# Hybrid attention and pooling block on 8 cores: earlier condition broadcast and key projection, a separate query root, modulation sums placed behind attention

## The chip, the cores and the metric

The kernel runs on one Trainium2 chip, on all 8 of its cores. The time is device time in microseconds of the slowest core, from one execution to the next; the median of a few executions is the figure that is compared. All times within an execution are counted from the start of the core's own span.

## What is computed

One transformer block on 1024 tokens of width 1024, batch 1, in float32. A condition vector c gives, through one large matrix, six modulation vectors (shift, scale and gate for each of two sub-layers). The first sub-layer is latent attention on 4 heads with a chunk-causal mask, beside a pooling mixer; the second is a SwiGLU feed-forward layer of width 2816.

```python
mod = (silu(c) @ w_ada + b_ada)               # 1024 x 6144
sh1, sc1, gt1, sh2, sc2, gt2 = split(mod, 6)
h = rmsnorm(x, g_mix) * (1 + sc1) + sh1
proj = h @ w_in                               # cq 256, ckv 128, kr 64, pooling input 512
c_q, c_kv = rmsnorm(cq, g_q), rmsnorm(ckv, g_kv)
q = c_q @ w_uq                                # 4 x (128 nope + 64 rope)
q_lat = q_nope @ w_uk                         # scores = q_lat.c_kv + rope(q_r).rope(kr)
o = softmax(scores * scale, mask) @ c_kv @ w_uv
x = x + gt1 * (concat([o, pool(proj[..., 448:])]) @ w_o)
h = rmsnorm(x, g_ffn) * (1 + sc2) + sh2
x = x + gt2 * ((silu(h @ w_gate) * (h @ w_up)) @ w_down)
return rmsnorm(x, g_final)
```

## The kernel before

Each core owns 128 tokens (one tile of queries) and computes keys and latents of all 1024 tokens itself, so there is no exchange between cores. The core's own tile is the second in its order; 16 tokens before it (the halo) are needed for the pooling windows. Every engine has its program written out by hand, and each instruction waits for semaphores; the order of the lines is the order on the engine.

All large weights come through one ring, RING, of 9 slots of 1 MB, filled by the sync queue in a fixed order, the list STREAM: scale of the first norm (pieces 0 to 3), shift (4 to 7), scale of the second norm SC2 (8 to 11), gate GT1 (12 to 15), two pieces of w_o, shift SH2 (18 to 21), gate GT2 (22 to 25), then 22 feed-forward pieces (gu) and 11 of the down projection. Piece i may only be issued when piece i - 9 has been used (`piece`, L290). Piece 16 stands behind waits for the pooling projections (u_done, L324 to L328) and for the latent queries (ql_done, L333). The pooling weights WPI come in two transfers, issued once the token squares are summed (L318, L319).

The modulation vectors are made in two ways. SC1, SH1 and GT2 are products on TensorE with 32 columns at a time (`scale_sums`, `sums`). SC2, GT1 and SH2 are sums on VectorE (`mod_sums`, L737): 24 tiles of 128x1024, 8 of each vector, two tiles to a ring piece. A tile of SC2 or SH2 is multiplied with CB and accumulated into a column; CB is silu(c) broadcast over the partitions, made by two TensorE matmuls from a diagonal matrix CDIAG (L1022) and copied by ScalarE (L472). A tile of GT1 is added to SUMG, which ScalarE and GpSimd then split into GATEHI (L563) and GATELO (L429). After these GpSimd splits the final gain (GAINHI, GAINLO, L434 and L435), in its program's order.

Order around the change:

- TensorE projects keys and latents of all tokens while x arrives in four parts (`project`, L985, with the scaled weights WKVS). Then come the token norms, the shift sums (`sums(0, q)`), `shift_columns`, the broadcast matmuls (L1022), the rest of `project(3, ...)`, the query projection (L1031), the shift of the keys (SHPART, L1034), `pool_inputs` 0 to 2 (L1044), the transposes of x (L1053), of the normed query latent CQ (L1057), `pool_inputs(3)`, rope and nope queries (L1063, L1068), key transposes, latent queries (L1079), and the scores of head 0.
- VectorE scales HT (the core's own rows), makes CDIAG (L726), adds the shift (L728), multiplies and reduces it over the weights (L729, L730), adds it to the latents TMO (L735), runs two modulation sums, takes one reciprocal root over nine columns, eight for the keys' latents and one for the queries (L765 on, `inverse_root`), makes CKV (L769), runs four sums, rotates the queries (L777), one sum, and subtracts the low parts that fp32r products need (L785 to L794).
- ScalarE squares the query and key latents in one run (L481, L484), then waits for the root, and makes CQ (L486) and CQT (L489).
- In the attention part, VectorE takes the row maxima (`row_max`), sums and copies (`inverse_sum`, `turned`, `latent_out`) of four heads. Between them stand 1, 2, 3, 3 and 2 modulation sums, and 6 after the last head; then SH2C and G2 (L851 to L853), the gated residual (L860, L861: GATED and X, x1 for short), and the norm of the second sub-layer.
- The output projection (L1187) takes w_o in four pieces and the pooled outputs. GT2's sums and the transposes of XN follow, and then the feed-forward layer (`first_gate_up` L1250, `gate_up` L1234, down L1284), in which each weight is split in two fp32r halves by GpSimd, ScalarE and VectorE.

## Time and profile before

| | us |
|---|---|
| median of 3 runs (lowest, highest) | 260.37 (258.74, 260.52) |
| the profiled execution | 258.86 |
| its span on the slowest core, core 4 | 257.1 |
| spans of all cores | 253.1 to 257.1 |
| busy TensorE / VectorE / ScalarE / GpSimd (core 4) | 228.5 / 207.9 / 86.0 / 103.6 |

The mean granted clock of TensorE is between 0.841 and 0.878 of full speed on the eight cores. DMA read 73.78 MB. Busy time is an average over stages: what a change in one stage is worth is read from which wait ends last there. A row of the chain gives the start, the duration and the work that the end of the execution depends on; a row of a timeline gives the same for an engine's instructions, and in brackets how long the engine stood idle before it and what released it.

### The profile page before, as it was taken

The page shows a single profiled execution, that of the slowest core. Times are in us where ns is not written, and L with a number is a line of the kernel's source. Part 1 is how long each engine was busy: PE and PEld are TensorE (multiplying, and loading weights), DVE is VectorE, ACT ScalarE, POOL GpSimd, SP SyncE. Part 2 cuts the span into 40 slices and gives each one's busy share as a digit, 9 for nine tenths or more (in the row PEclk, how much of TensorE's full clock was granted, in tenths as well). Part 3 has the DMA queues.
Part 4 walks back from the last instruction along what each step waited for, and adds up shares of the span by engine and source line. Part 5 has one row for each costly group of instructions (what it writes and reads, how often), then busy time and mean ns, then how long its engine had stood idle before and what let it go on. Part 6 is the DMA issues. An engine that isn't in the chain of part 4 may idle for free.

```text
span 257.1 us, 3120 instructions; the slowest of 8 cores (253.1 to 257.1 us)
## 1 busy us (share of the span) xinstructions
PE 228.5 (89%) x1120; PEld 178.8 (70%) x1120; DVE 207.9 (81%) x287; ACT 86.0 (33%) x161; POOL 103.6 (40%) x99
## 2 busy tenths in 40 slices
PE   6779999699589998799959999999999999999970
PEld 6558887369578777744424867788888888888850
DVE  0573776494999899999489999989999999999923
ACT  2024330044147442310219652333333334333011
POOL 4000000005906880046330964355556565555421
PEclk9799999769979999998876888888888888888886
DMA  5999999999999999999999999999999999980002
GB/s 124 302 323 343 345 334 348 334 334 356 335 343 322 306 325 345 330 356 331 327 308 256 364 277 263 363 263 356 335 310 367 330 321 354 309 265 10 0 1 82
DMA packets 17312, 74.52 MB, mean 290 GB/s; under 512 B 2312, under 2 KB 2440, under 8 KB 12816
## 3 DMA queue, kind: packets, MB, share of 16 engines
q1 hardware_dynamic: 17296, 74.31, 88.6%
q8 instruction: 9, 0.15, 0.2%
q14 instruction: 7, 0.06, 0.1%
HBM read 73.78 MB, written 0.52 MB: 289 GB/s over the span
## 4 chain that ended last, share of the span: by engine, by line
PE 57%; DMA 19%; DVE 15%; SPq 3%; ACT 2%; issue 2%; DVEq 0%
PE PS L1234 25%; PE PS L1284 13%; DMA XT<-in_x_t 10%; DMA RING<-in_stream 9%; PE PS L1187 6%; DVE SUMG L750 4%; PE PS L1250 3%; DVE RING L756 2%; DVE NEGM L800 1%; PE PS L1044 1%; PE PS L943 1%; PE PS L961 1%; PE PS L1259 1%; SPq L294 1%; DVE PT L813 1%
## 5 line engine op out<-in xcount | busy, mean ns | idle before, releaser
L874 DVE TENSOR_TENSOR RINGLO<-RING,RINGHI 128x1024 fp32r<-128x1024 f32 (+1 forms) x74 | 95.6, 1344 | 0.0
L439 POOL TENSOR_SCALAR RINGHI<-RING 128x1024 fp32r<-128x1024 f32 (+1 forms) x38 | 64.2, 1706 | 55.7 <-PE PS L1234 28.2
L573 ACT ACTIVATE RINGHI<-RING 128x1024 fp32r<-128x1024 f32 (+1 forms) x36 | 32.4, 960 | 11.2 <-PE PS L1284 11.2
L1234 PE MATMUL PS<-RINGLO,H2THI 128*128 128x512 f32 x80 | 35.9, 449 | 0.0
L1234 PE MATMUL PS<-RINGHI,H2THI 128*128 128x512 f32 x80 | 34.6, 433 | 0.0
L1234 PE MATMUL PS<-RINGHI,H2TLO 128*128 128x512 f32 x80 | 34.6, 433 | 0.0
L756 DVE SCALAR_TENSOR_TENSOR RING<-RING,CB 128x1024 f32<-128x1024 f32 x16 | 25.0, 1609 | 0.4 <-DMA RING<-in_stream 0.4
L991 PE MATMUL PS<-WKVS,XT 128*128 128x192 f32 x128 | 23.5, 336 | 1.1 <-DMA XT<-in_x_t 1.1
L991 PEld LDWEIGHTS PS<-WKVS,XT 128*128 128x128 f32 x128 | 21.4, 195 | 3.5 <-issue 2.3
L372 POOL MEMSET SUMG<- 128x1024 f32 x1 | 1.0, 959 | 52.8 <-PE PS L991 52.8
L1234 PEld LDWEIGHTS PS<-RINGLO,H2THI 128*128 128x128 f32 x80 | 17.5, 218 | 3.9 <-DVE RINGLO L874 0.4
L1234 PEld LDWEIGHTS PS<-RINGHI,H2TLO 128*128 128x128 f32 x80 | 17.4, 218 | 3.6
L1234 PEld LDWEIGHTS PS<-RINGHI,H2THI 128*128 128x128 f32 x80 | 17.5, 219 | 3.5 <-issue 0.3
L1284 PE MATMUL PS<-RINGLO,ATHI 128*128 128x512 f32 x44 | 19.2, 437 | 0.0
L1284 PE MATMUL PS<-RINGHI,ATLO 128*128 128x512 f32 x44 | 19.0, 433 | 0.0
L1284 PE MATMUL PS<-RINGHI,ATHI 128*128 128x512 f32 x44 | 19.0, 433 | 0.0
L593 ACT ACTIVATE SG<-PS 128x256 f32<-128x256 f32 x11 | 4.2, 383 | 43.3 <-PE PS L1234 41.8
L943 PE MATMUL PS<-RING,CREP 128*32 128x512 f32 x64 | 9.6, 726 | 1.7 <-DMA RING<-in_stream 1.7
L1284 PEld LDWEIGHTS PS<-RINGHI,ATLO 128*128 128x128 f32 x44 | 9.6, 218 | 2.0
L1284 PEld LDWEIGHTS PS<-RINGHI,ATHI 128*128 128x128 f32 x44 | 9.6, 218 | 1.9
L1284 PEld LDWEIGHTS PS<-RINGLO,ATHI 128*128 128x128 f32 x44 | 9.6, 218 | 1.9
L460 ACT ACTIVATE XSQ<-XT 128x2048 f32<-128x2048 f32 x4 | 7.6, 1910 | 9.1 <-DMA XT<-in_x_t 9.1
(236 smaller groups left out, 377.4 us busy)
## 6 DMA issues: line engine op xcount, KB each, us to landing
RING<-in_stream SPq DMA_DIRECT2D x58, 512.0 KB, 15.0
RING<-in_stream SPq DMA_DIRECT2D x26, 1024.0 KB, 22.9
XT<-in_x_t SPq DMA_DIRECT2D x4, 1024.0 KB, 19.7
RING<-in_stream SPq DMA_DIRECT2D x16, 256.0 KB, 10.6
WPI<-in_w_pin SPq DMA_DIRECT2D x2, 1024.0 KB, 18.4
WO<-in_w_o SPq DMA_DIRECT2D x2, 1024.0 KB, 15.2
...
```

The costliest lines, as they stand in the source:

```text
L439: make_hi(pool, n, lambda hi, raw: pool.tensor_scalar(hi, raw, 1.0, 0.0, ALU.mult, ALU.add).then_inc(S["w_pool"], 1))
L460: act.activation(XSQ[:, q % 2], XT[:, q], ACT.Square).then_inc(S["squared"], 1)
L573: make_hi(act, n, lambda hi, raw: act.activation(hi, raw, ACT.Copy).then_inc(S["w_act"], 1))
L750: then(dve.scalar_tensor_tensor(SUMG[:], tile, CS[:, k:k + 1], SUMG[:], ALU.mult, ALU.add))
L756: ins = dve.scalar_tensor_tensor(tile, tile, 1.0, CB[:], ALU.mult, ALU.mult, accum_out=CSUM[:, int(m == SH2), k:k + 1])
L874: dve.tensor_tensor(RINGLO[:, slot, cols], RING[:, slot, cols], RINGHI[:, n % HI_SLOTS, cols].bitcast(F32), ALU.subtract).then_inc(S["w_lo ...
L943: ins = pe.matmul(PS[32 * g:32 * g + 32, SUM_BANK[i], :], CREP[:, 2 * q + par, :], w[:, par, half(hf)], start=(q == 0), stop=(q == 3), til ...
L991: ins = pe.matmul(PS[:, t // 2, (t % 2) * KV:(t % 2 + 1) * KV], XT[:, q, a, tok(t)], WKVS[:, 2 * q + a], start=(q == 0 and a == 0 and t % ...
L1187: ins = pe.matmul(PS[:, hf, :], Y[:, 2 * q + a], w[:, a, half(hf)], start=(z == 0 and a == 0), stop=(z == 3 and a == 1))
L1234: ins = pe.matmul(PS[:, GU_BANK[j % 3], :], H2T[a][:, 4 * kh + k], w[b][:, k], start=(kh == 0 and k == 0 and z == 0), stop=(kh == 1 and k ...
L1250: ins = pe.matmul(PS[:, GU_BANK[0], :], H2T[a][:, 4 * kh + k], w[b][:, k], start=(kh == 0 and k == 0 and z == 0), stop=(kh == 1 and k == 3 ...
L1284: ins = pe.matmul(PS[:, hf, :], AT[x_][:, f], w[y_][:, b % 4], start=(f == 0 and z == 0), stop=(f == FT - 1 and z == 2))
```

## The change

Four things are changed; the semaphores kvq_ss and rskq_ready are replaced by q_ss, kv_ss, rsq_ready and rskv_ready.

1. CDIAG is VectorE's first instruction; the two broadcast matmuls stand where ten warm-up matmuls (`keep_busy(10)`) stood, and ScalarE copies CB ahead of the second small eviction EV.
2. On TensorE the whole of the last key projection comes ahead of the shift sums, and the transposes of x come behind `shift_columns`. The eviction of the shift sums stands behind the key copies on ScalarE. The reduce over the shift becomes three additions.
3. The queries have a root of their own, ahead of the shift copy. `pool_inputs` are spread as 0 and 1, CQ transposes, 2, queries, 3. The squares of the latents stand behind CQT on ScalarE; QN stands ahead of the second pooling copy.
4. The 24 modulation sums of VectorE are split as 3 (behind the query rotation), 1, 2, 2, 2, 1 between the heads, and 13 after the last, in place of 2, 4, 1, then 1, 2, 3, 3, 2, and 6.

The diff, with unchanged lines and the renamed semaphores left out:

```diff
...
+            if q == 1:
+                act.wait_ge(S["cb_done"], 1)
+                for hf in range(2):
+                    act.activation(CB[:, half(hf)], PS[:, CB_BANK[hf], :], ACT.Copy).then_inc(S["cb_ready"], 1)
             act.activation(EV[:, (q % 2) * 2 * P:(q % 2 + 1) * 2 * P], PS[:, SC_BANK[q], 0:2 * P], ACT.Copy).then_inc(S["sc_ev"], 1)
...
-        act.wait_ge(*used("ada", 4 * SH1 + 3))
-        act.wait_ge(S["sc_sel"], 4)
-        act.activation(EV[:], PS[:, SUM_BANK[0], :], ACT.Copy).then_inc(S["ev_ready"], 1)
...
             act.activation(TMO[:, t], ...)
+        act.wait_ge(*used("ada", 4 * SH1 + 3))
+        act.wait_ge(S["sc_sel"], 4)
+        act.activation(EV[:], PS[:, SUM_BANK[0], :], ACT.Copy).then_inc(S["ev_ready"], 1)
...
-        act.wait_ge(S["latents_ready"], 1)
-        for t in range(NT):
-            act.activation(CKV[:, t], TMO[:, t, 0:LAT], ACT.Square, accum_out=SSKQ[:, t:t + 1]).then_inc(S["kvq_ss"], 1)
-        act.wait_ge(S["rskq_ready"], 1)
+        act.wait_ge(S["rsq_ready"], 1)
...
         ins.then_inc(S["cqt_ready"], 1)
+        act.wait_ge(S["latents_ready"], 1)
+        for t in range(NT):
+            act.activation(CKV[:, t], TMO[:, t, 0:LAT], ACT.Square, accum_out=SSKQ[:, t:t + 1]).then_inc(S["kv_ss"], 1)
...
         pool_in_out(0)
+        act.wait_ge(S["qn_done"], 1)
+        act.activation(QN[:].rearrange("p h n -> p (h n)"), PS[:, 5, :], ACT.Copy).then_inc(S["qn_ready"], 1)
         pool_in_out(1)
...
+        dve.tensor_tensor(CDIAG[:], across(IDENT[:], KT, P), over(CS[:], KT, P), ALU.mult).then_inc(S["cdiag_ready"], 1)
         dve.wait_ge(S["angles_in"], 32)
...
         then(dve.tensor_tensor(SHP[:], WKV[:], over(SHC[:], KT, KV), ALU.mult))
-        dve.tensor_reduce(SHPART[:], SHP[:].rearrange("p k n -> p n k"), AX.X, ALU.add).then_inc(S["shp_ready"], 1)
+        then(dve.tensor_tensor(SHP[:, 0:4], SHP[:, 0:4], SHP[:, 4:8], ALU.add))
+        then(dve.tensor_tensor(SHP[:, 0:2], SHP[:, 0:2], SHP[:, 2:4], ALU.add))
+        dve.tensor_tensor(SHPART[:], SHP[:, 0], SHP[:, 1], ALU.add).then_inc(S["shp_ready"], 1)
+
+        dve.wait_ge(S["q_ss"], 1)
+        then(dve.tensor_scalar(NV[:, 0, NT:], SSKQ[:, NT:], 1.0 / QR, EPS, ALU.mult, ALU.add))
+        inverse_root(RSKQ[:, NT:], (NV[:, 0, NT:], NV[:, 1, NT:]))
+        dve.sem_inc(S["rsq_ready"], 1)
         dve.wait_ge(S["shift_done"], 1)
...
-        mod_sums(2)
-        dve.wait_ge(S["kvq_ss"], NT + 1)
...
-        inverse_root(RSKQ[:], (NV[:, 0], NV[:, 1]))
+        dve.wait_ge(S["kv_ss"], NT)
+        then(dve.tensor_scalar(NV[:, 0, 0:NT], SSKQ[:, 0:NT], 1.0 / LAT, EPS, ALU.mult, ALU.add))
+        inverse_root(RSKQ[:, 0:NT], (NV[:, 0, 0:NT], NV[:, 1, 0:NT]))
...
-        mod_sums(4)
...
-        mod_sums(1)
+        mod_sums(3)
...
         turned(1)
-        mod_sums(3)
+        mod_sums(2)
...
         inverse_sum(3)
-        mod_sums(3)
+        mod_sums(2)
...
         turned(3)
-        mod_sums(2)
+        mod_sums(1)
         latent_out(3)
-        mod_sums(6)
+        mod_sums(13)
...
         scale_columns(0)
-        keep_busy(10)
+        pe.wait_ge(S["cdiag_ready"], 1)
+        for hf in range(2):
+            ins = pe.matmul(PS[:, CB_BANK[hf], :], ONES[:], CDIAG[:, 4 * hf:4 * hf + 4], start=True, stop=True)
+        ins.then_inc(S["cb_done"], 1)
...
-        project(3, range(3, 5))
+        project(3, range(3, NT))
         for q in range(4):
             sums(0, q)
         shift_columns()
...
-        project(3, range(5, NT))
+        pe.wait_ge(S["k_out"], NT)
+        for k in range(KT):
+            ins = pe.transpose(PS[:, k // 4, tok(k % 4)], XT[:, k // 2, k % 2, tok(1)], IDENT[:])
+        ins.then_inc(S["x_T"], 1)
...
-        for g in range(3):
+        for g in range(2):
             pool_inputs(g)
...
         ins.then_inc(S["cq_T"], 1)
-        pool_inputs(3)
+        pool_inputs(2)
         pe.wait_ge(S["cqt_ready"], 1)
...
         ins.then_inc(S["qn_done"], 1)
+        pool_inputs(3)
         pe.wait_ge(S["krot_ready"], 1)
...
         pe.wait_ge(S["kv_ready"], 1)
+        pe.wait_ge(S["u_out"], 2)
...
```

## Rows read from the trace of the kernel before

**Rows 1.** The page: its first line, and the DMA share in 40 slices.
```profile
span 257.1 us, 3120 instructions; the slowest of 8 cores (253.1 to 257.1 us)
...
DMA  5999999999999999999999999999999999980002
```

**Rows 2.** Chain that ended last, in order of time: start us, us, what.
```profile
40.28 22.74 DMA RING<-in_stream
...
71.45 0.48 ACT CQ L486
...
130.41 0.17 DVE NV L864
...
131.91 0.17 DVE NV L653
...
138.11 6.52 PE PS L1250 x24
```

**Rows 3.** Timeline of VectorE, 90 to 140: start, us, instruction, [idle before <-releaser].
```profile
95.49 4.03 DVE L750 SCALAR_TENSOR_TENSOR SUMG<-RING,CS,SUMG 128x1024 f32<-128x1024 f32 x3
...
110.16 0.35 DVE L821 SCALAR_TENSOR_TENSOR OL<-PS,CC,RB 128x128 f32<-128x128 f32 x1
...
111.56 1.22 DVE L756 SCALAR_TENSOR_TENSOR RING<-RING,CB 128x1024 f32<-128x1024 f32 x1
...
112.71 3.36 DVE L756 SCALAR_TENSOR_TENSOR RING<-RING,CB 128x1024 f32<-128x1024 f32 x1
...
116.00 2.04 DVE L756 SCALAR_TENSOR_TENSOR RING<-RING,CB 128x1024 f32<-128x1024 f32 x1
...
117.97 3.35 DVE L756 SCALAR_TENSOR_TENSOR RING<-RING,CB 128x1024 f32<-128x1024 f32 x1
...
122.79 0.17 DVE L853 SCALAR_TENSOR_TENSOR G<-G,CC 128x8 f32<-128x8 f32 x1
...
126.08 0.69 DVE L860 TENSOR_TENSOR GATED<-PS,GT 128x512 f32<-128x512 f32 x1 [3.13 <-PE PS L1187]
...
128.86 0.69 DVE L861 TENSOR_TENSOR X<-X,GATED 128x512 f32<-128x512 f32 x1
```

**Rows 4.** Timeline of GpSimd, the same stretch.
```profile
112.46 2.53 POOL L429 TENSOR_TENSOR GATELO<-SUMG,GATEHI 128x1024 fp32r<-128x1024 f32 x1 [15.54 <-ACT GATEHI L563]
...
117.05 3.19 POOL L435 TENSOR_TENSOR GAINLO<-GROW,GAINHI 1x1024 fp32r<-1x1024 f32 x1
```

**Rows 5.** Timeline of all engines, 40 to 60.
```profile
47.53 1.06 PE L943 MATMUL PS<-RING,CREP 128*32 128x512 f32 x8 [1.75 <-DMA RING<-in_stream]
...
51.04 3.76 PE L1022 MATMUL PS<-CDIAG,ONES 128*128 128x512 f32 x4
...
52.69 1.75 DVE L729 TENSOR_TENSOR SHP<-WKV,SHC 128x1536 f32<-128x1536 f32 x1
...
54.48 2.83 DVE L730 TENSOR_REDUCE SHPART<-SHP 128x192 f32<-128x1536 f32 x1
...
57.07 3.19 PE L1031 MATMUL PS<-WQ,HT 128*128 128x256 f32 x14
```

**Rows 6.** Timeline of all engines, 60 to 67.
```profile
60.85 6.04 PE L1044 MATMUL PS<-HT,WPI 128*128 128x144 f32 x48
...
61.45 1.23 DVE L735 TENSOR_TENSOR TMO<-TMO,SHIFT 128x1024 f32<-128x1024 f32 x1
...
66.48 0.69 DVE L765 TENSOR_SCALAR NV<-SSKQ 128x8 f32<-128x8 f32 x1
```

**Rows 7.** WPI: time from issue to landing; and TensorE of core 2 there.
```profile
DMA to landing us min/median/max: 16.8/18.4/19.9
...
58.26 5.17 PE L1044 MATMUL PS<-HT,WPI 128*128 128x144 f32 x40 [0.87 <-DMA WPI<-in_w_pin]
```

**Rows 8.** Window 49 to 56: length, busy (count) PE PEld DVE ACT POOL, PEclk, DMA, GB/s.
```profile
49.00:56.00 7.00, 6.69 (x18) 4.63 (x19) 4.72 (x4) 1.42 (x4) 0.00 (x0) 0.52 0.99 333
```

**Rows 9.** Core 0's timeline of VectorE: the first gated product.
```profile
128.76 0.69 DVE L860 TENSOR_TENSOR GATED<-PS,GT 128x512 f32<-128x512 f32 x1 [4.00 <-PE PS L1187]
```

More of the change, by code:

```diff
@@ L220, in hybrid_block @@
         ev_ready gate_sums sel_done mod_ready gate_done gate_out sc_ev sc_sel sc_read wkvs_ready squared xs_ready ss_done rs_ready k_done k_out
-        ht_ready shp_ready cdiag_ready cb_done cb_ready shift_done shift_ready kv_ready krot_ready q_done kvq_ss rskq_ready latents_ready cq_ready cq_T cqt_ready u_done u_out pooled
+        ht_ready shp_ready cdiag_ready cb_done cb_ready shift_done shift_ready kv_ready krot_ready q_done q_ss kv_ss rsq_ready rskv_ready latents_ready cq_ready cq_T cqt_ready u_done u_out pooled
         kvT kvt_ready krT krh_ready qn_done qn_ready qr_done qrn_ready ql_done ql_ready qr_T qrh_ready mask_ready score_copy score_lo
@@ L464, in _ @@
                 act.activation(SQUART[:], ANG[:], ACT.Sin, scale=0.25).then_inc(S["sin_ready"], 1)
-        act.wait_ge(*used("ada", 4 * SH1 + 3))
-        act.wait_ge(S["sc_sel"], 4)
-        act.activation(EV[:], PS[:, SUM_BANK[0], :], ACT.Copy).then_inc(S["ev_ready"], 1)
-        act.wait_ge(S["cb_done"], 1)
-        for hf in range(2):
-            act.activation(CB[:, half(hf)], PS[:, CB_BANK[hf], :], ACT.Copy).then_inc(S["cb_ready"], 1)
         act.wait_ge(S["rs_ready"], 1)
@@ L660, in first_shift @@
             then(dve.tensor_tensor(SHC[:].rearrange("p (h j) -> p h j", h=2), sums, bias.rearrange("p (h j) -> p h j", h=2), ALU.add))
+        dve.wait_ge(S["act_silu"], 1)
+        dve.wait_ge(S["pool_const"], 1)
+        dve.tensor_tensor(CDIAG[:], across(IDENT[:], KT, P), over(CS[:], KT, P), ALU.mult).then_inc(S["cdiag_ready"], 1)
         dve.wait_ge(S["angles_in"], 32)
@@ L721, in _ @@
         then(dve.tensor_tensor(HT[:], HT[:], across(NEWT[:, 2, NT:], KT, OWNW), ALU.mult))
-        dve.wait_ge(S["act_silu"], 1)
-        dve.wait_ge(S["pool_const"], 1)
-        dve.tensor_tensor(CDIAG[:], across(IDENT[:], KT, P), over(CS[:], KT, P), ALU.mult).then_inc(S["cdiag_ready"], 1)
         first_shift()
@@ L760, in mod_sums @@
             tiles += n
-        mod_sums(2)
-        dve.wait_ge(S["kvq_ss"], NT + 1)
-        dve.tensor_scalar(NV[:, 0, 0:NT], SSKQ[:, 0:NT], 1.0 / LAT, EPS, ALU.mult, ALU.add)
-        then(dve.tensor_scalar(NV[:, 0, NT:], SSKQ[:, NT:], 1.0 / QR, EPS, ALU.mult, ALU.add))
-        inverse_root(RSKQ[:], (NV[:, 0], NV[:, 1]))
-        dve.sem_inc(S["rskq_ready"], 1)
+        dve.wait_ge(S["kv_ss"], NT)
+        then(dve.tensor_scalar(NV[:, 0, 0:NT], SSKQ[:, 0:NT], 1.0 / LAT, EPS, ALU.mult, ALU.add))
+        inverse_root(RSKQ[:, 0:NT], (NV[:, 0, 0:NT], NV[:, 1, 0:NT]))
+        dve.sem_inc(S["rskv_ready"], 1)
+        dve.wait_ge(S["rskv_ready"], 1)
         dve.tensor_tensor(CKV[:], TMO[:, :, 0:LAT], over(RSKQ[:, 0:NT], NT, LAT), ALU.mult).then_inc(S["kv_ready"], 1)
-        mod_sums(4)
         dve.wait_ge(S["qr_done"], 1)
@@ L1002, in _ @@
         scale_columns(0)
-        keep_busy(10)
+        pe.wait_ge(S["cdiag_ready"], 1)
+        for hf in range(2):
+            ins = pe.matmul(PS[:, CB_BANK[hf], :], ONES[:], CDIAG[:, 4 * hf:4 * hf + 4], start=True, stop=True)
+        ins.then_inc(S["cb_done"], 1)
         for q in range(3):
             project(q, range(0, 3))
+            if q == 1:
+                pe.wait_ge(S["cb_ready"], 2)
             scale_sums(q + 1)
@@ L1019, in _ @@
         shift_columns()
-        pe.wait_ge(S["cdiag_ready"], 1)
-        for hf in range(2):
-            ins = pe.matmul(PS[:, CB_BANK[hf], :], ONES[:], CDIAG[:, 4 * hf:4 * hf + 4], start=True, stop=True)
-        ins.then_inc(S["cb_done"], 1)
-        project(3, range(5, NT))
+        pe.wait_ge(S["k_out"], NT)
+        for k in range(KT):
+            ins = pe.transpose(PS[:, k // 4, tok(k % 4)], XT[:, k // 2, k % 2, tok(1)], IDENT[:])
+        ins.then_inc(S["x_T"], 1)
         pe.wait_ge(S["ht_ready"], 1)
-        pe.wait_ge(S["cb_ready"], 2)
         pe.wait_ge(S["q_in"], 16)
@@ L1036, in pool_inputs @@
         def pool_inputs(g):
-            if g == 0:
-                pe.wait_ge(S["k_out"], NT)
-            if g == 2:
-                pe.wait_ge(S["ht_ready"], 1)
             for k in range(KT):
@@ L1047, in pool_inputs @@
                 ins.then_inc(S["u_done"], 1)
-        for g in range(3):
+        for g in range(2):
             pool_inputs(g)
-        for k in range(KT):
-            ins = pe.transpose(PS[:, k // 4, tok(k % 4)], XT[:, k // 2, k % 2, tok(1)], IDENT[:])
-        ins.then_inc(S["x_T"], 1)
         pe.wait_ge(S["cq_ready"], 1)
```

4 lines of the change are left out of this document (1 added, 3 removed).

## The prediction

> **What bounds the kernel now.** I read the page first, then the chain that ended last in order of time, then the timelines of VectorE, GpSimd and TensorE around the change. The page [rows 1] says that the DMA engines are busy at 9 tenths or more from the second slice to the 35th and nearly idle after. The chain [rows 2] says more. It is a transfer until 63.0 us (40.28 + 22.74), then VectorE's first scale sums (L756) and the joint root until 71.45, then queries, attention, output projection, and from 138.11 the feed-forward matmuls without a gap. From there to the end it is TensorE at a steady pace, so the change is worth what it moves this start, one for one, as long as the weights are there. They should be: the DMA engines never run empty before it.
>
> Between attention and 138.11 lies the place that decides. VectorE leaves the last head at 110.5 (OL, 110.16 + 0.35) and works through the last six of the 24 sums; a sum alone takes 1.15 us (next start, 112.71, less 111.56), but three of those beside GpSimd take 3.36, 2.04 and 3.35 [rows 3], while GpSimd splits the gates and the final gain [rows 4]. It ends at 122.96, and then waits 3.13 us for TensorE's output projection until 126.08. So VectorE has 3.1 us to spare there, and not more. On core 0 the wait is 4.00 us [rows 9]. The x1 rows end at 129.55 (128.86 + 0.69).
>
> **The change, part by part** (times on core 4, the slowest).
>
> (a) Condition broadcast early. CDIAG (as large as a sum, 1.2 us) goes ahead of the position work of VectorE, which only starts at 8.53 for want of the frequencies: hidden. The two broadcast matmuls take the place of ten warm-up matmuls. They took 3.76 us at half clock, 51.04 to 54.8 [rows 5, 8]; at full clock it is half that. They run ahead of the first tokens, which arrive at about 15.5: hidden. ScalarE's two copies (1.1 us together) delay one small eviction ahead of tokens that land at 22.6: nothing. Taken away: 3.8 us of TensorE at 51.
>
> (b) Key projection ahead of the shift sums. The six late matmuls run while the last shift piece is still in transfer; that piece lets TensorE start at 47.53 [rows 5]. Ten matmuls from 41.5 end at 45.0, three pieces of sums then end at 47.8, the last at 48.8: 0.2 us later than now. ScalarE's eight key copies start at 45.2 and end at 47.8, before the sums are there. Eight transposes of x (1.0 us) go behind the shift columns, in the gap in which VectorE makes HT (until 52.8 to 53.0). The query matmuls therefore start at 53.0 instead of 57.07. They take 3.2 us (57.07 to 60.3) and end at 56.3: 4.1 us sooner.
>
> (c) Shift column. The reduce of 2.83 us [rows 5] becomes three adds of 768, 384 and 192 elements. The product row gives 1.75 us for 1536; by halves, with the fixed part, 0.93 + 0.52 + 0.33 = 1.8 us. Saved 1.0 us, end about 56.5.
>
> (d) Own root for the queries. The nine-column root now goes from 66.48 to 71.4: 4.9 us, because several of its tiny instructions last 0.6 to 0.7 (the L765 row [rows 6]) beside GpSimd's rotation of the keys. A one-column root took 1.67 us (130.41 to 132.08 [rows 2]). After the square (0.4, done 56.7) the query root ends at 58.4, then the shift copy, and the addition of 1.23 us [rows 6] ends at 60.1 instead of 62.7. CQ could be made at 58.5 instead of 71.45. This is where the 13 us seem to be won.
>
> (e) They are not, because TensorE is held next. pool_inputs(0) stands ahead of the CQ transposes and needs both halves of WPI. The second half is issued at 39.73 and lands 19.9 us later [rows 7], at 59.6. On core 2, which comes there earlier, the trace already shows this wait (the row that starts at 58.26 [rows 7]). Of the 32 weight-pass matmuls of groups 0 and 1, 24 remain then; at 6.04/48 = 0.126 us each [rows 6] they end at 62.7. CQ is transposed by 63.1, CQT by 63.8. Only then does ScalarE, in its order, square the latents (2.45 us: 66.3). The key root with GpSimd finished (its rotation starts 2.8 us sooner and has VectorE idle beside it: done about 65) costs about 1.9 us instead of 4.9, by the one-column row and one more product in each weighing. So the key scale is ready at 68.3 and CKV at 69.6, against 72.7. If GpSimd still holds it up, up to 3.0 us are lost again; I take 1.9 because the rotation is over.
>
> Here is a rule to weigh. The 0.6 to 0.7 us beside 0.15 for the same sizes are what [rows 2, 6] show, and a sum grows from 1.15 to 3.36 while GATELO runs [rows 3, 4]. The Trainium skill, "SBUF — State Buffer", section "Who interferes with whom", says that a VectorE instruction with two SBUF inputs and a GpSimd instruction that reads SBUF take an exclusive lock for a whole instruction. By that rule the key root costs its bare 1.9 us only where GpSimd is silent, and the trace agrees; with GpSimd still rotating it would be 4.9.
>
> (f) VectorE's order after this. Query rotation 1.4 us (71.1); three sums 3.5 (74.6) instead of the 2 + 4 + 1 that stood in this stretch; low parts 4.1 (78.7); one sum; row_max(0) at 79.8 instead of 85.16. Gained here: 5.4 us. VectorE idles from 60.1 to 66.3 in it, where two sums stood before.
>
> (g) Attention. The gaps hold 2, 3, 3, 2 sums now and 2, 2, 2, 1 after: between 4.0 us (three sums at 4.03/3 = 1.34, as the three in the row at 95.49 [rows 3]) and 1.3 us (all but one hidden). TensorE's score, turn and value matmuls take over parts of it; stepping through with its durations gives 2.6. So the last head is out at 110.5 - 5.4 - 2.6 = 102.5, 8.0 us sooner.
>
> (h) Thirteen sums behind attention in place of six. Five gate sums at 1.34 are 6.7, eight at 1.15 are 9.2. GpSimd's three splits again fall among them, since they wait for the gate sums: the excess is 3.36 + 2.04 + 3.35 - 3 x 1.15 = 5.3 us [rows 3]. With 0.5 for the last small ones VectorE is ready at 102.5 + 6.7 + 9.2 + 5.3 + 0.5 = 124.2. TensorE's output projection, 15.6 us for the first half (110.5 to 126.08), is ready at 118.1, so it now waits 6 us for VectorE, where VectorE waited 3.1 for it. Two products and two additions take 3.5 us as now (129.55 - 126.08), though both halves are there: I allow one GpSimd lock. x1 ends at 127.6 to 127.9 instead of 129.55. The gate split is ready at 113, one us before TensorE wants it.
>
> Past x1 nothing is changed: 8.6 us to the feed-forward, then its pace. The sync queue passes its pooling and query waits 6 to 8 us sooner; it is behind sums at three slots later, but the weights still queue on full DMA engines (slot of the last shift piece free at about 123.7, now 122.4). So nothing is won or lost there.
>
> Sum: -5.4 - 2.6 + (13 sums less 6: 6.7 + 2.3 = 9.0, of which 3.1 was spare, so 5.9) = -2.1; with the rounding in (h) -1.7 to -2.0. The profiled execution took 258.86 us (span 257.1), which gives 257.0. The median of the runs shown, 260.37, is 1.5 above that execution, and would give 258.5. I say 258.0, between them.
>
> **Rivals.** (A) The full eight us arrive: about 250. It needs sums that keep up with the projection; against it stand 21.6 us of VectorE work after the last head against 15.6 of TensorE. 3 in 100. (B) TensorE isn't held by WPI or VectorE loses less to GpSimd: WPI landing at 57 gives 1.8 more, and a missed split another 1 to 2; 3 to 4.5 us gained, 254.5 to 256.5. For it speaks that cores like core 0 have 4.00 us of spare, one more than core 4. 30 in 100. (C) TensorE's clock: it was 0.52 from 49 to 56 [rows 8], that is mostly 1.2 GHz, after it had idled at 46 to 47.5. Now it is busy through that stretch, but idles up to 2 us before 59.6. If it falls there, 24 pool matmuls cost 3 us more and all behind them, and the gain is gone: 259 to 260.4. 20 in 100. (D) Slower: half clock from 49 through the query and pool matmuls. Queries then take 3.3 us more and are still hidden by WPI, the 32 pool matmuls take 8 instead of 3 after 59.6, and the CQ transposes come at 68. That is 5 us against a gain of 2, some 261.5 to 263. It decides from the point at which CQ is transposed later than about 65. Against it: in [rows 8] the clock rose again by 56 under steady work. 8 in 100. (E) GpSimd's pooling chain, 6 to 8 us earlier, falls on the sums and low parts of (f) and (g): an instruction held up for another's length loses 0.5 to 1.2 us (the tiny ones of [rows 6] lost 0.5, a sum beside the gain split 0.9 [rows 3]), three of them 1.5 to 3, so 258.5 to 260. 9 in 100. This is the exclusive lock of the Trainium skill, "SBUF — State Buffer", "Who interferes with whom", at another place. My forecast itself: 30 in 100.
>
> **How the numbers follow.** About 1% (2.6 us) is what a measurement here can tell from none. (A) and (B) are faster, and of the forecast a small part: 0.38. (C), (E) and nearly all of the forecast are within 1%: 0.53. (D) and a rest: 0.09. The range takes (B)'s lower half and the upper ends of (C) and (E): 255.3 to 260.6. The likeliest case alone: 257.0 to 259.0.
>
> **What would show it.** Right: GATED (L860) no longer waits for TensorE; eight sums' excess beside GATELO and the gain split; row_max(0) near 80; the last OL near 102.5; pool_inputs waiting for WPI; a VectorE gap of some 6 us behind the TMO addition; TensorE idle between its gate sums and the transposes of XN; the first L1250 near 136. Wrong: CQ transposed before 61 or after 65; a key root over 3 us; a feed-forward that waits for RING; a granted clock in the feed-forward other than before.

## The result, and the profile after

The change makes the kernel slower. The changed kernel took 264.25 us (median of 5, 263.15 to 265.68), the kernel before 258.74 us beside it (257.43 to 260.52): a ratio of 1.0178, with an interval of 1.0115 to 1.024. The ratios in this document are not ratios of medians: they compare only executions in the faster of two states, since in some executions of any of these kernels one die shows a lower clock and takes longer, as in the profiled ones of e3, e4 and e11. A second, later comparison gave 1.017 (e10 below). The profiled execution took 264.16 us, with a span of 262.3 us on core 0 against 257.1 us [rows 1]. The steps below are read on core 4 of both kernels, as in the prediction; its span went from 257.1 to 260.6 us, and core 0 is named where it is meant.

The page after, its first line and the DMA share:

```profile
span 262.3 us, 3093 instructions; the slowest of 8 cores (258.6 to 262.3 us)
...
DMA  5999999999999999679999999999999999940002
```

Against [rows 1] there is a new dip in the 17th and 18th slices, where RING slots are held by sums that now come later (on core 4 the sync queue waits up to 9.3 us for one, where its longest wait there was 7.4). The feed-forward does not wait for it: its L1235 groups show 0.1 us of idle time. To see where time went, cut core 4 into three stretches with the same ends in both kernels: the start of the TMO addition, row_max(0), the end of the last OL, and the first GATED; the fourth row spans all three. Columns as in [rows 8]. Before:

```profile
61.45:85.16 23.71, 18.99 (x130) 17.56 (x129) 22.67 (x43) 10.29 (x31) 14.83 (x16) 0.93 0.98 331
85.16:110.51 25.35, 21.68 (x148) 18.80 (x146) 23.24 (x39) 9.52 (x23) 10.12 (x21) 1.00 1.00 333
110.51:126.08 15.57, 15.52 (x35) 7.36 (x36) 12.38 (x15) 2.35 (x4) 8.23 (x4) 0.86 1.00 343
61.45:126.08 64.63, 56.19 (x312) 43.73 (x311) 58.30 (x93) 22.16 (x58) 33.18 (x40) 0.94 0.99 335
```

And after:

```profile
60.12:84.02 23.90, 17.98 (x117) 16.32 (x118) 16.31 (x33) 9.71 (x31) 18.51 (x27) 0.90 1.00 344
84.02:107.11 23.09, 21.98 (x148) 19.46 (x147) 18.96 (x36) 9.53 (x23) 3.56 (x10) 0.96 0.98 321
107.11:129.64 22.53, 19.28 (x54) 7.90 (x54) 21.84 (x25) 2.46 (x4) 9.44 (x5) 0.88 0.89 279
60.12:129.64 69.52, 59.24 (x318) 43.68 (x318) 57.12 (x92) 21.69 (x58) 31.51 (x41) 0.91 0.96 316
```

The third busy column is VectorE. Over the whole way it did the same work, 57.1 us against 58.3, but it was idle for 12.4 us (69.52 - 57.12) where it had been idle for 6.3. The first stretch says why: four sums fewer stand in it (4 in place of 8), VectorE is busy 6.4 us less, and the stretch is as long as before. The three sums taken out of attention did shorten the second stretch, by 2.3 us. All seven come back in the last stretch, which grows by 7.0 us. So four of the sums were moved out of a place where VectorE then had nothing else to do, and all seven into the place where it is the bound.

The timeline of core 4 after, in order of time:

```profile
52.12 5.25 PE L1037 MATMUL PS<-WQ,HT 128*128 128x256 f32 x16 [0.79 <-DVE HT L727]
...
60.12 1.23 DVE L741 TENSOR_TENSOR TMO<-TMO,SHIFT 128x1024 f32<-128x1024 f32 x1
...
60.24 3.21 PE L1046 MATMUL PS<-HT,WPI 128*128 128x144 f32 x24 [1.57 <-DMA WPI<-in_w_pin]
...
63.29 0.38 PE L1056 MATMUL PS<-IDENT,CQ 128*128 128x128 f32 x2
...
66.69 0.17 DVE L769 TENSOR_SCALAR NV<-SSKQ 128x8 f32<-128x8 f32 x1 [5.35 <-ACT CKV L490]
...
66.91 1.06 POOL L390 TENSOR_SCALAR KRB<-MASKK 2x1024 fp32r<-2x1024 f32 x1
...
66.98 1.02 DVE L647 TENSOR_SCALAR NV<-NV 128x8 f32<-128x8 f32 x1
...
68.36 0.61 POOL L390 TENSOR_SCALAR QRB<-MASKQ 2x512 fp32r<-2x512 f32 x1 [0.39 <-PE PS L1067]
...
68.44 0.56 DVE L649 TENSOR_SCALAR NV<-NV 128x8 f32<-128x8 f32 x1
...
73.03 1.56 POOL L390 TENSOR_SCALAR KRA<-KRA 64x512 fp32r<-64x512 f32 x1 [0.19 <-POOL KRA L390]
...
74.04 1.62 DVE L762 SCALAR_TENSOR_TENSOR RING<-RING,CB 128x1024 f32<-128x1024 f32 x1
...
79.78 0.80 PE L1107 MATMUL PS<-CKVTHI,QLLO 128*128 128x512 f32 x1 [4.30 <-DVE QRA L792]
80.37 0.63 PE L1111 MATMUL PS<-KRA,QRA 128*128 128x512 f32 x1
80.80 0.63 PE L1112 MATMUL PS<-KRB,QRB 66*128 66x512 f32 x1
...
84.02 1.22 DVE L802 TENSOR_REDUCE NEGM<-PS 128x1 f32<-128x1024 f32 x1 [1.72 <-PE PS L1115]
...
87.30 1.23 DVE L802 TENSOR_REDUCE NEGM<-PS 128x1 f32<-128x1024 f32 x1 [1.86 <-PE PS L1115]
```

TensorE waits for WPI at 60.24 and VectorE pauses 5.35 us before the key root, both as forecast. What was not: the root, whose small instructions again stretch from 0.17 to 1.02 and 0.56, while GpSimd makes KRB and QRB; two of the sums beside GpSimd's copies (1.62 each); and TensorE, which waits 4.30 us while VectorE finishes its three sums and makes the low parts, and then runs the scores at the half clock. A score matmul starts every 0.43 us (80.37, 80.80) and VectorE waits for both of the first two heads. The clock's window rows (last columns: PEclk, DMA share, GB/s), first after, then before:

```profile
74.60:79.70 5.10, 0.47 (x1) 0.19 (x1) 5.07 (x8) 2.11 (x3) 4.31 (x8) 0.95 1.02 348
79.70:86.00 6.30, 6.22 (x15) 4.93 (x16) 3.95 (x7) 0.53 (x1) 5.50 (x13) 0.50 1.04 321
```

```profile
79.70:86.00 6.30, 5.79 (x35) 4.71 (x34) 6.09 (x11) 4.09 (x7) 5.19 (x10) 1.00 0.93 289
```

In the same 6.3 us TensorE gets through 15 matmuls at 1.2 GHz; before, it did 35, some of them smaller, at 2.4.

On core 0, the slowest of this execution, the clock fell once more, and earlier:

```profile
61.08 6.12 PE L1046 MATMUL PS<-HT,WPI 128*128 128x144 f32 x24 [2.33 <-DMA WPI<-in_w_pin]
```

Its granted clock is 1.00 from 56 to 58.7 us, then TensorE waits 2.33 us for WPI, and from 61 to 67 it is 0.50: the 24 matmuls that take 3.21 us on core 4 take 6.12, and CQ is transposed at 67.0. Then the tail on core 4, VectorE and GpSimd after:

```profile
106.76 0.35 DVE L823 SCALAR_TENSOR_TENSOR OL<-PS,CC,RB 128x128 f32<-128x128 f32 x1 [1.02 <-issue]
107.03 6.77 DVE L756 SCALAR_TENSOR_TENSOR SUMG<-RING,CS,SUMG 128x1024 f32<-128x1024 f32 x5
...
116.36 3.36 DVE L762 SCALAR_TENSOR_TENSOR RING<-RING,CB 128x1024 f32<-128x1024 f32 x1
...
119.64 2.04 DVE L762 SCALAR_TENSOR_TENSOR RING<-RING,CB 128x1024 f32<-128x1024 f32 x1
...
121.62 3.36 DVE L762 SCALAR_TENSOR_TENSOR RING<-RING,CB 128x1024 f32<-128x1024 f32 x1
...
128.46 0.96 DVE L853 TENSOR_TENSOR SH2C<-CSUM,CC 128x8 f32<-128x8 f32 x1
...
129.64 0.69 DVE L862 TENSOR_TENSOR GATED<-PS,GT 128x512 f32<-128x512 f32 x1
```

```profile
115.20 3.43 POOL L429 TENSOR_TENSOR GATELO<-SUMG,GATEHI 128x1024 fp32r<-128x1024 f32 x1 [26.72 <-ACT GATEHI L563]
118.89 1.73 POOL L434 TENSOR_SCALAR GAINHI<-GROW 1x1024 fp32r<-1x1024 f32 x1 [0.26 <-POOL GATELO L429]
120.70 3.19 POOL L435 TENSOR_TENSOR GAINLO<-GROW,GAINHI 1x1024 fp32r<-1x1024 f32 x1
```

GATED has no wait in front of it any more (3.13 us in [rows 3]): VectorE is the bound. It starts at 129.64, before at 126.08, and the first feed-forward matmul at 141.1 in place of 138.0.

### The profile page after: what moved, and what is told of

Same layout as the page of the kernel before. It is cut to its first block, busy times and chain, and to the rows that moved or that the text cites. A ratio compares the mean times of both kernels' runs of the same rounds, so it can differ in the third digit from the quotient of the medians.

```text
span 262.3 us, 3093 instructions; the slowest of 8 cores (258.6 to 262.3 us)
## 1 busy us (share of the span) xinstructions
PE 225.9 (86%) x1100; PEld 178.1 (68%) x1100; DVE 205.8 (78%) x297; ACT 85.6 (33%) x161; POOL 97.7 (37%) x99
## 4 chain that ended last, share of the span: by engine, by line
PE 57%; DVE 21%; DMA 14%; issue 3%; ACT 3%; SPq 1%; DVEq 0%; ACTq 0%
PE PS L1235 24%; PE PS L1285 13%; DMA WPI<-in_w_pin 8%; DVE RING L762 7%; DMA RING<-in_stream 5%; PE PS L993 5%; DVE SUMG L756 3%; PE PS L1046 2%; DVE RINGLO L876 2%; PE PS L1140 2%; PE PS L971 1%; PE PS L1260 1%; PE PS L1107 1%; PE PS L1124 1%; PE PS L1111 1%
## 5 line engine op out<-in xcount | busy, mean ns | idle before, releaser
L876 DVE TENSOR_TENSOR RINGLO<-RING,RINGHI 128x1024 fp32r<-128x1024 f32 (+1 forms) x74 | 94.5, 1329 | 0.2 <-ACT RINGHI L573 0.2
L439 POOL TENSOR_SCALAR RINGHI<-RING 128x1024 fp32r<-128x1024 f32 (+1 forms) x38 | 60.8, 1619 | 58.5 <-PE PS L1235 32.1
L1235 PE MATMUL PS<-RINGLO,H2THI 128*128 128x512 f32 x80 | 36.1, 451 | 0.1
L1235 PE MATMUL PS<-RINGHI,H2THI 128*128 128x512 f32 x80 | 34.7, 433 | 0.0
L1235 PE MATMUL PS<-RINGHI,H2TLO 128*128 128x512 f32 x80 | 34.6, 433 | 0.0
L993 PE MATMUL PS<-WKVS,XT 128*128 128x192 f32 x128 | 22.7, 331 | 0.0
L993 PEld LDWEIGHTS PS<-WKVS,XT 128*128 128x128 f32 x128 | 20.8, 191 | 2.3 <-issue 1.4
L1235 PEld LDWEIGHTS PS<-RINGLO,H2THI 128*128 128x128 f32 x80 | 17.5, 218 | 4.4 <-DVE RINGLO L876 1.0
L1235 PEld LDWEIGHTS PS<-RINGHI,H2TLO 128*128 128x128 f32 x80 | 17.5, 219 | 3.5
L1235 PEld LDWEIGHTS PS<-RINGHI,H2THI 128*128 128x128 f32 x80 | 17.5, 219 | 3.3 <-issue 0.3
L1046 PE MATMUL PS<-HT,WPI 128*128 128x144 f32 x64 | 11.6, 351 | 2.8 <-DMA WPI<-in_w_pin 2.8
L1046 PEld LDWEIGHTS PS<-HT,WPI 128*128 128x128 f32 x64 | 10.8, 244 | 3.3 <-DMA WPI<-in_w_pin 3.3
L429 POOL TENSOR_TENSOR GATELO<-SUMG,GATEHI 128x1024 fp32r<-128x1024 f32 x1 | 3.4, 3425 | 25.6 <-ACT GATEHI L563 25.6
L1203 PE MATMUL PS<-IDENT,XN 128*128 128x128 f32 x8 | 2.0, 428 | 11.9 <-DVE XN L869 11.9
```

The lines of the kernel that those rows point to most:

```text
L429: then(pool.tensor_tensor(GATE[LO][:], SUMG[:], GATE[HI][:].bitcast(F32), ALU.subtract))
L439: make_hi(pool, n, lambda hi, raw: pool.tensor_scalar(hi, raw, 1.0, 0.0, ALU.mult, ALU.add).then_inc(S["w_pool"], 1))
L876: dve.tensor_tensor(RINGLO[:, slot, cols], RING[:, slot, cols], RINGHI[:, n % HI_SLOTS, cols].bitcast(F32), ALU.subtract).then_inc(S["w_lo ...
L993: ins = pe.matmul(PS[:, t // 2, (t % 2) * KV:(t % 2 + 1) * KV], XT[:, q, a, tok(t)], WKVS[:, 2 * q + a], start=(q == 0 and a == 0 and t % ...
L1046: ins = pe.matmul(PS[:, U_BANK[g // 2], (g % 2) * OWNW:(g % 2 + 1) * OWNW], WPI[:, k, tok(g)], HT[:, k], start=(k == 0), stop=(k == KT - 1))
L1235: ins = pe.matmul(PS[:, GU_BANK[j % 3], :], H2T[a][:, 4 * kh + k], w[b][:, k], start=(kh == 0 and k == 0 and z == 0), stop=(kh == 1 and k ...
```

## The experiments

Every ratio is to the kernel before, with its 95% interval. "Mean" is over the eight cores of the profiled execution, each time the start of the instruction, which for the kernel before gives: CQ transposed 70.8, row_max(0) 84.9, last OL 110.6, GATED 126.9, first feed-forward matmul 138.3; and for the changed kernel 63.2, 83.7, 106.2, 129.5, 141.2. A second profiled execution of the changed kernel (e10) gives 82.7 for row_max(0) and 129.1 for GATED, so a difference of 1 us between two means says little.

**e1, the sums in their old places.** The changed kernel with 2 and 4 sums around the key scale, 1 after the rotation, 3, 3, 2 in attention and 6 behind.

```diff
+        mod_sums(2)
         dve.wait_ge(S["kv_ss"], NT)
...
+        mod_sums(4)
         dve.wait_ge(S["qr_done"], 1)
...
-        mod_sums(13)
+        mod_sums(6)
```

> The changed kernel with VectorE's 24 sums put back where they stood before (2, 4, 1 ahead of attention, 1, 2, 3, 3, 2 in it, 6 behind). Theory S (the sums behind attention cost the time, VectorE being 6 to 9 us late for the gated residual): the last head comes some 2 us later than in the changed kernel, but only six sums follow, so the first gated product starts 3 to 5 us sooner (125 to 127 on core 4, against 129.6), and the kernel is 3 to 5 us faster than the changed one, 0 to 1% faster than the one before. Theory C (TensorE's half clock in the first scores costs it, whatever the sums): the half clock at 80 to 86 us stays, because VectorE still holds TensorE up ahead of the scores, and the time is within 1 us of the changed kernel, 1.5 to 2% slower than before.

1.0057 (1.002 to 1.0094). CQ is transposed 8.2 us sooner in the mean (62.6), and row_max(0) is where it was (85.0): with the sums in their old places, parts (a) to (e) gain nothing up to there. On core 4 VectorE is done at 83.2, 1.9 us sooner than before, but the scores again come at half clock (granted 0.50 from 74.6 to 86) and it waits for them:

```profile
84.95 1.23 DVE L804 TENSOR_REDUCE NEGM<-PS 128x1 f32<-128x1024 f32 x1 [1.72 <-PE PS L1117]
```

GATED starts at 128.4 on core 4, where 125 to 127 was expected, and the kernel is still 0.6% slower than the one before, not equal or faster: both theories hold in part.

**e2, the new places alone.** The kernel before with no sums around the joint root, 3 after the rotation, 2, 2, 1 in attention and 13 behind.

```diff
-        mod_sums(2)
         dve.wait_ge(S["kvq_ss"], NT + 1)
...
-        mod_sums(4)
...
-        mod_sums(6)
+        mod_sums(13)
```

> The kernel before with nothing changed but where the 24 sums stand (3, then 1, 2, 2, 2, 1, then 13). Theory S: the nine sums of this side are no longer in VectorE's way but its sums start later, so the first gated product slips from 126 to 131 to 133 and the kernel is 2 to 3% slower than before, more than the whole change. Theory C: no new idle time of TensorE ahead of the scores beyond what VectorE's order gives, so within 1% of before.

1.0193 (1.0124 to 1.0262), as slow as the whole change, where it was expected to be slower still. The last OL is 3.2 us sooner in the mean (107.4), GATED 4.1 later (131.0). The new places alone are enough for the loss.

**e3, TensorE kept busy.** The changed kernel with small products in front of the first scores.

```diff
             if h == 0:
                 pe.wait_ge(S["x_own"], 2)
+                for _ in range(20):
+                    pe.matmul(PS[:, 0, 0:P], ONES[:], ONES[:], start=True, stop=True)
```

> The changed kernel with 20 small matmuls of ones (about 4.5 us) on TensorE behind the latent transposes, ahead of the first score matmul, into a bank that the scores overwrite. Theory C: the granted clock stays at 1.0 from 75 to 86 us, the two first score sets take 2.3 us each instead of 4.1 and 3.4, row_max(0) comes 1.5 to 2 us sooner, and the kernel gains 2 to 3 us on the changed one. Theory S: the same trace in attention, gain of the last head 2 us, and that gain arrives one for one, since VectorE works without a pause from there to the residual; it still leaves the kernel 0.5 to 1% slower than before. If neither (the clock of the tail decides): the heads come sooner and the time does not follow.

1.0052 (1.0008 to 1.0097), against 1.017 to 1.018 without them. The clock stays at 2.4 GHz on core 4, and row_max(0) needs no wait:

```profile
79.70:86.00 6.30, 5.88 (x30) 4.46 (x29) 5.29 (x11) 1.55 (x3) 5.51 (x13) 1.00 1.01 344
```

```profile
81.88 1.23 DVE L802 TENSOR_REDUCE NEGM<-PS 128x1 f32<-128x1024 f32 x1
```

In the mean row_max(0) is 2.5 us sooner and GATED 2.6. So the half clock in the scores costs about 1.2%.

**e4, CQ transposed ahead of the pooling projections.**

```diff
-        for g in range(2):
-            pool_inputs(g)
-
         pe.wait_ge(S["cq_ready"], 1)
...
         ins.then_inc(S["cq_T"], 1)
+        for g in range(2):
+            pool_inputs(g)
```

> The changed kernel with the transposes of CQ ahead of pool_inputs(0) and (1), so that they don't wait behind the second half of WPI. Both theories: CQ is transposed at 60.3 instead of 63.5, the squares and the key root come 3 us sooner, VectorE's pause shrinks from 5.35 to about 2.2 us. Theory S: all of it arrives, 2 to 3 us faster than the changed kernel. Theory C: the pool matmuls now stand between the scores and the CQ chain; if TensorE's idle time ahead of the scores grows no longer, the half clock stays and the gain is 2 to 3 us too; if the rotation of keys on GpSimd now runs beside the key root, its 3 us come back and the gain is below 1 us.

0.9997 (0.9955 to 1.0039), 1.8% under the changed kernel. CQ is transposed at 59.0 in the mean, row_max(0) at 78.5, 5.2 us sooner; GATED 126.5. That is more than the 2 to 3 us expected, and the order of TensorE's work is not all of it: on core 4 TensorE waits 0.63 us ahead of the low parts of the scores in place of 4.30, and from 75 to 86 the granted clock is 0.81 on all cores, nowhere the half. VectorE's pause shrinks, but its root now falls beside GpSimd's rotation and lasts from 61.36 to 65.7, 4.3 us:

```profile
61.36 0.17 DVE L769 TENSOR_SCALAR NV<-SSKQ 128x8 f32<-128x8 f32 x1 [2.53 <-ACT CKV L490]
```

**e5, the pause filled.** Two of the thirteen late sums put into it.

```diff
+        mod_sums(2)
         dve.wait_ge(S["kv_ss"], NT)
...
-        mod_sums(13)
+        mod_sums(11)
```

> The changed kernel with two of the 13 late sums moved into VectorE's pause between the addition of the key shift and the key root (2 there, 11 behind). Theory S (every sum behind the last head costs its length): the first piece lands at 61.5 to 63, so the two sums run from there to 65 to 66.5 and beside GpSimd's rotation, 1.7 us each; the pause ends at 66.7 anyway. The first gated product comes 2.3 us sooner than in the changed kernel (127.3 on the mean core against 129.6) if the root is not held up, 1 to 1.5 sooner if it slips by one lock. Kernel 0.5 to 1% faster than the changed one, still 1% slower than before. Theory P (the pause is no pause, GpSimd fills it): the root slips by the two sums, no gain.

1.0045 (1.0004 to 1.0086). GATED comes 2.6 us sooner in the mean (126.9) though row_max(0) is 0.5 later (84.2): sums in the pause are nearly free. But GpSimd's rotation, held up beside them, now ends at 69.6 instead of 66.8 on core 4 and falls on the root, which lasts 4.9 us (67.06 to 72.0).

**e6, the final gain split early.** GpSimd splits GAIN before the gates, in attention.

```diff
+        pool.wait_ge(S["gfin_in"], 16)
+        pool.wait_ge(S["s_done"], HEADS)
+        then(pool.tensor_scalar(GAIN[HI][0:1], GROW[0:1], 1.0, 0.0, ALU.mult, ALU.add))
...
         pool.wait_ge(S["gate_hi"], 1)
```

> The changed kernel with GpSimd's split of the final gain (two instructions on one partition) ahead of the gate split, so that it runs during attention, once the last scores are made, instead of beside the late sums. Theory L (what stretches the sums is GpSimd's exclusive use of what both read, about 0.9 + 2.2 us for these two): two of the three long sums of 3.36, 2.04 and 3.36 us shrink to 1.15, one stays; some of it comes back between 97 and 103 us in attention, where VectorE has idle time. First gated product 2 to 3 us sooner, 0.8 to 1.1% faster than the changed kernel. Theory R (the long sums come from the ring or the broadcast tile being read by something else): they stay as long as they were.

1.0015 (0.998 to 1.005), 1.6% under the changed kernel. One long sum is left, beside GATELO, and the last OL is where it was (106.86 on core 4):

```profile
115.31 3.36 DVE L762 SCALAR_TENSOR_TENSOR RING<-RING,CB 128x1024 f32<-128x1024 f32 x1
118.60 1.22 DVE L762 SCALAR_TENSOR_TENSOR RING<-RING,CB 128x1024 f32<-128x1024 f32 x1
...
125.98 0.69 DVE L862 TENSOR_TENSOR GATED<-PS,GT 128x512 f32<-128x512 f32 x1
```

**e7, the last sums made short.** The last seven sums run over 64 of their 1024 columns, so that part of the modulation vectors is left out of the computation.

```diff
+                    if z >= 17:
+                        tile = tile[:, 0:64]
```

> The changed kernel, whose last seven sums (of the shift of the second sub-layer) run over 64 of their 1024 columns: this part of the computation is left out, and the ring slots are freed as before. It measures what these seven cost where they stand. Theory S: 7 x 1.0 us and two of the three locks less, so VectorE is ready 8 to 10 us sooner, TensorE's projection becomes the last (last head + 16.5), the first gated product comes at 122.5 to 123.5 on the mean core instead of 129.6, and the kernel is 2.3 to 2.8% faster than the changed one. If the tail's clock or the weights' arrival decides: the first feed-forward matmul comes 6 us sooner and waits for RING or the time follows by less than half.

0.9898 (0.9845 to 0.995). GATED falls by 9.5 us in the mean, to 120.0, where 122.5 to 123.5 was expected, and the time by 2.8%: VectorE's late sums set the end. Core 4 shows something else as well. A sum of 64 columns, 0.21 us alone, lasts 2.36 beside GATELO and 2.35 beside GAINLO:

```profile
113.08 0.22 DVE L764 SCALAR_TENSOR_TENSOR RING<-RING,CB 128x64 f32<-128x64 f32 x1
113.23 2.36 DVE L764 SCALAR_TENSOR_TENSOR RING<-RING,CB 128x64 f32<-128x64 f32 x1
...
116.95 2.35 DVE L764 SCALAR_TENSOR_TENSOR RING<-RING,CB 128x64 f32<-128x64 f32 x1
```

**e9, the early gain split alone.** The same edit as e6 on the kernel before.

> The kernel before with nothing changed but the final gain's split on GpSimd ahead of the gate split. It tells whether the kernel before was bound by VectorE behind attention as the changed one is. Theory S: VectorE's sums end 3 us sooner, but the first gated product waits for TensorE's projection as it did (3.1 to 4.6 us of slack), so the wait grows to 6 to 7 us and the time stays within 0.3% of before. If VectorE bound the kernel before too, it would be 1% faster, as the same edit made the changed kernel 1.6% faster.

1.0076 (1.0041 to 1.0111): no gain, and a small loss whose cause stays open (three gate sums in attention last 4.77 us beside the moved split, 4.03 in [rows 3], but GATED is only 0.3 us later in the mean). VectorE's sums end 3 us sooner, and it waits for the projection instead:

```profile
125.68 0.69 DVE L860 TENSOR_TENSOR GATED<-PS,GT 128x512 f32<-128x512 f32 x1 [5.92 <-PE PS L1187]
```

Before, GpSimd's locks on the late sums were paid out of VectorE's spare time. After, they are paid in full: the same edit is worth nothing there and 1.6% here.

**e10, the changed kernel again**, beside e9 and e11.

> The changed kernel itself once more, beside the kernel before on this chip, as the measure for the runs that start from it. Every theory: 1.2 to 2% slower than before; VectorE ready for the first gated product 23 us after the start of the last head's product, the clock of TensorE at half for some 3 to 6 us at the first scores.

264.29 us, 1.017 (1.0112 to 1.0229).

**e11, no sums ahead of attention.** The three after the rotation moved behind attention too.

```diff
-        mod_sums(3)
...
-        mod_sums(13)
+        mod_sums(16)
```

> The changed kernel with the three sums ahead of the scores moved behind attention too (0, then 1, 2, 2, 2, 1, then 16). Theory C (TensorE's half clock in the first scores comes of its wait for these three sums): TensorE idles 1.5 us or less ahead of the scores instead of 4.3, the clock stays at 1.0 from 75 to 86, row_max(0) comes 3.5 + 1.5 to 2 us sooner (78.5 on the mean core), the last head 5 us sooner (101). Theory S: three more sums behind cost 3.5 us, so the first gated product gains 1 to 2 us at most, and the gate sums, all eight behind attention, are ready only 14 us after the last head and hold TensorE up for some 3 us, which costs nothing as VectorE is later still. Kernel 0 to 1% faster than the changed one. If slots freed late starve the ring (tiles 9 on are freed 3 to 5 us later), the feed-forward waits for its first weights and the kernel is slower than the changed one.

1.0054 (1.0015 to 1.0093). On core 4 TensorE waits 0.97 us ahead of the scores in place of 4.30, its granted clock does not fall to half (1.00 or 0.81 from 75 to 86 on all cores), row_max(0) is at 77.6 and the last OL at 100.5 in the mean, 5.7 us sooner than in the changed kernel. GATED is at 127.2: sixteen sums now stand behind attention, and it is still 2.4 us sooner than with thirteen. On core 4 GpSimd is silent beside the key root until 69.61, and every instruction of it but the last, which takes 0.52, takes 0.16 or 0.17 us:

```profile
67.94 0.17 DVE L769 TENSOR_SCALAR NV<-SSKQ 128x8 f32<-128x8 f32 x1 [7.97 <-ACT CKV L490]
...
68.22 0.17 DVE L647 TENSOR_SCALAR NV<-NV 128x8 f32<-128x8 f32 x1
...
69.10 0.17 DVE L644 TENSOR_TENSOR NV<-RSKQ 128x8 f32<-128x8 f32 x1
```

**e8, what follows from these.** CQ transposed first (e4), 12 products ahead of the scores (e3), the gain split early (e6), one sum between row_max(0) and row_max(1), two in place of one after the last turn, and eleven behind.

```diff
         row_max(0)
+        mod_sums(1)
         row_max(1)
...
         turned(3)
-        mod_sums(1)
+        mod_sums(2)
...
-        mod_sums(13)
+        mod_sums(11)
```

> All that the reading so far points to: the changed kernel with CQ transposed ahead of the pool projections, 12 small matmuls ahead of the first scores, the gain split ahead of the gate split, and the sums as 3, 1, 1 (between the row maxima of heads 0 and 1), 2, 2, 2, 2 and 11. From the single runs, gains over the changed kernel of 1.8% and part of 1.2% overlap (both end TensorE's half clock in the first scores), the gain split adds 0.8 to 1.1, two sums less behind 0.8. Theory S with L: first gated product at 121 to 123 on the mean core, first feed-forward matmul at 133, 1 to 2% faster than the kernel before. If GpSimd's locks only move: within 0.5% of the run with CQ first alone, equal to the kernel before.

254.68 us (254.0 to 256.15), 0.9848 (0.9786 to 0.9909): faster than both kernels. Last OL 104.4, GATED 120.9 in the mean, 16.5 us apart, little more than the 15.57 of TensorE's projection in the kernel before.

## Why the prediction missed

It said 258.0 us, 255.3 to 260.6, and gave slower by over 1% a chance of 0.09. By its own steps, on core 4:

| step | before | forecast | after |
|---|---|---|---|
| (d) end of the TMO addition | 62.7 | 60.1 | 61.3 |
| (e) CQ transposed (end) | 72.4 | 63.1 | 63.7 |
| (e) key scale ready | 71.4 | 68.3 | 69.9 |
| (f) three sums done | - | 74.6 | 77.1 |
| (f) row_max(0) | 85.2 | 79.8 | 84.0 |
| (g) last head out | 110.5 | 102.5 | 107.1 |
| (h) first GATED | 126.1 | 124.2 | 129.6 |
| x1 | 129.6 | 127.6 to 127.9 | 132.5 |

**(a) to (c)** came, but one price was wrong: the sixteen query matmuls began at half clock (granted 0.50 from 52.1 to 54.0, 0.82 from there to 57.4) and took 5.25 us, not 3.2, so the query root ended at 59.6 in place of 58.4 and the addition 1.2 us late. (The 3.2 was short even for the kernel before: the row at 57.07 [rows 5] holds 14 of the sixteen, and the next instruction starts at 60.53.) On core 4 it cost nothing, because **(e)** held there: WPI let TensorE go on at 60.24, and the transposes of CQ started at 63.3 in place of 72.0. Nearly all of that gain is then on the board. In e1 it brings nothing up to row_max(0), and of what reaches VectorE on core 4 (1.9 us) the half clock takes 1.7.

**(e), the key root: the first term that was mis-sized.** It was taken at 1.9 us, "because the rotation is over". The rotation ended at 66.8, not at 65, and was not the end of GpSimd's work: it went on to make KRB and QRB, and the root took 3.2 us (66.69 to 69.9), over the 3 us that the prediction named as a sign against it. e4 puts the root beside the rotation itself and gets 4.3; e11 puts it where GpSimd is silent but for its last instruction and gets 2.3 (67.94 to 70.2), or 1.9 without the 0.35 by which that one is longer. The rule weighed there, the exclusive lock of the Trainium skill, "SBUF — State Buffer", "Who interferes with whom", served: the root cost its bare price only where GpSimd was silent. The assumption that it would be silent was wrong. And the rule as weighed spoke of instructions with two SBUF inputs, while the two held up here (66.98 and 68.44) have one: the measurement decides, and one-input instructions are not safe. The squares came 0.4 us late as well, so this step accounts for 1.6 us.

**(f), the step that failed.** The three sums took 4.2 us for 3.5, two of them held up by GpSimd's copies of KRA and QRA: 0.9 more with the last rotation instruction. That is the mechanism of rival (E) with another part of GpSimd's work, at less than its price of 1.5 to 3 us. The rest is TensorE's clock, a term that the prediction put at nothing here. The prediction had VectorE as the bound and scores that are there when it asks. But VectorE's three sums stood between TensorE and its low parts, TensorE waited 4.30 us (0.97 in e11, without these sums), and row_max(0) came 1.72 us after VectorE was ready, since ten score matmuls then started every 0.43 us in place of 0.23. This is the mechanism of rival (C) at another place: (C) had the clock fall in the wait for WPI before 59.6, where on core 4 it stayed at 1.00 through 60.24. e3, e4, e8 and e11 take the half clock of the scores away in four forms, and row_max(0) comes at 81.2, 78.5, 79.7 and 77.6 in the mean. Together row_max(0) was 4.2 us late, and the gain of 5.4 up to it was 1.1 on core 4.

On core 0, the slowest of the profiled execution, rival (C) came true at its own place and price as well: the 24 pool matmuls took 6.12 us for 3.21, CQ was transposed at 67.0, past the 65 that the prediction named as a sign against it, row_max(0) came at 86.5 and GATED at 132.4, 2.8 later than on core 4. It is not the same core in every execution: in e10 it was core 1 (4.88 us).

**(g)** held within half a microsecond: 23.1 us from row_max(0) to the last head, 22.7 forecast, although VectorE waited 1.86 us for the second head's scores too.

**(h)** held in its mechanism: five gate sums in 6.77 us (6.7), one sum at 3.36, one at 2.04, one at 3.36, and an unforeseen 0.96 for SH2C beside GpSimd's conversion of a weight piece. 22.5 us for 21.7. The projection was ready long before. e7 shows from the other side that these sums set the end: 9.5 us off GATED takes 2.8% off the time.

The miss at GATED on core 4 is then 1.6 (key scale) + 0.9 (sums) + 1.7 (scores at half clock) + 0.4 (attention) + 0.8 (sums behind it) = 5.4 us, and 124.2 became 129.6. The forecast gain was the difference of two larger numbers, 8.0 us won ahead and 5.9 lost behind. The loss was certain, since VectorE has the work in any case, and the win hung on six steps in a row; the chance of 0.09 for slower did not weigh that. The rival on the slower side, (D), had its half clock from 49 through the query and the pool matmuls: the first did begin at it, but on core 4 the pool matmuls ran at 1.00.

From GATED on core 4 loses nothing more until the feed-forward, and 0.4 us after it. The median lost 5.5 us where core 4 lost 3.5. Part of the rest is the clock at the end. The window 225 to 249 of core 0 before, of core 2 before, and of core 0 after:

```profile
225.00:249.00 24.00, 22.89 (x101) 18.61 (x100) 22.98 (x26) 5.57 (x11) 12.77 (x11) 1.00 0.29 97
...
225.00:249.00 24.00, 19.85 (x76) 16.13 (x74) 18.45 (x29) 3.68 (x9) 10.55 (x10) 0.80 0.07 25
```

```profile
225.00:249.00 24.00, 24.00 (x93) 19.97 (x92) 23.96 (x26) 6.40 (x10) 12.60 (x11) 0.81 0.32 104
```

Core 0 is among the last to reach the feed-forward in both (141.2 and 143.5). Before, it had the full clock at the end and needed 115.2 us from there (256.4 - 141.2); after, it had 0.81 and needed 118.8 (262.3 - 143.5). The other cores fit: before, cores 0, 1, 6 and 7 had 1.00 in this window and needed 115.0 to 115.4 us from the first feed-forward matmul, the other four had 0.80 or 0.81 and needed 119.1 to 119.6; after, all eight had 0.81 and needed 118.7 to 119.5. In the mean of the profiled executions the spans grew by 5.0 us, 3.0 of them ahead of the feed-forward and 2.0 within it. This differs from one execution to the next: in e10, the changed kernel again, cores 0 and 1 had 0.96 and needed 115.9 and 115.8. No run isolated it, so how much of the median it explains is open.
